# Bias tables stored in runs, GpSimd's masks ahead of its next loads, two weight splits moved to GpSimd and one moved forward in each projection

## The chip, the cores and the metric

The kernel runs on one core of a Trainium2 chip. The core has five engines that run side by side, each its own list of instructions in order: TensorE (PE, with its weight loads listed as PEld), VectorE (DVE), ScalarE (ACT), GpSimd (POOL) and SyncE (SP), and 16 DMA engines. Engines wait for one another by semaphores that the kernel sets by hand. The metric is the device time in microseconds (us); less is better.

## The reference

A trunk of two layers for 512 tokens of width 1024, in float32. Layer 0 mixes tokens by attention in a neighbourhood of an 8 x 64 grid, with a bias that depends on the relative position; layer 1 by attention in a sliding window. Each is followed by an MLP.

```python
h = rms_norm(x, mix_norm[i])
if i % N_MIXERS == 0:
    x = x + neighbourhood_attention(h, na_w_qkv[j], na_rpb[j], na_w_o[j])
else:
    x = x + sliding_window_gqa(h, swa_w_qkv[j], swa_sinks[j], t5_rel_table, swa_w_o[j])
h = rms_norm(x, mlp_norm[i])
x = x + squared_relu_mlp(h, mlp_w_in[i], mlp_w_out[i])
...
# in neighbourhood_attention, for every row r of queries
s = jnp.einsum('bchd,brckhd->bhcrk', q_r, k_win).astype(jnp.float32)
bias = jnp.transpose(rpb_c[:, dr], (0, 2, 1, 3))
s = s + bias[None].astype(jnp.float32)
```

## The kernel before

**Dense work.** All weights come as a stream of 180 chunks of 128 x 1024 floats (8 blocks of 128 x 128), through two buffers `w_raw`. Each product is made of three matmuls in a reduced format (L370 to L372): high part by high part, high by low, low by high. So every chunk is split before PE takes it: ACT casts it to its high part `w_hi` (L733), DVE subtracts that from `w_raw` to make the low part `w_lo` (`split_weights`, L997 to L1000). `w_split` counts the finished low parts; PE's `part` waits for it (L364), and SP loads chunk c into its buffer once the low part of chunk c - 2 is made (L252). Chunk c + 2 can be cast only when PE has used chunk c.

**Order.** Nothing is scheduled by a tool: each engine's order is that of the code in its block, and every wait is written out.

**Start of the first attention.** `rpb_pad` holds the relative bias, 16 heads in 16 partitions, 15 rows of 64 floats (31 of them used). For each of 16 query columns a shifted copy is stored to a DRAM table `rpb_dram`, even columns by SP (L268), odd ones by POOL (L290); a copy takes 48 of every 64 floats. When all are stored, POOL loads the bias of a pair of heads in 8 DMAs (`load_na_bias`, L298), two pairs being held at a time, and adds the window's mask, four instructions for each half of a pair (`masked_bias`, L310). DVE takes the result in `na_logits` (L1090), after its splits and after `nsink` (L1319), which waits for the sinks that POOL loads (L333). Then ACT makes exponents (L777) and normalises (L812), PE transposes (`na_transpose`, L463), ACT and DVE split the values, PE transposes the next values (L432), and so on.

**Output projections.** After each attention 8 chunks give 8 tiles of x. For k = 0 to 7 DVE adds tile k to x (L1146, L1155) and prepares it for the next norm with ACT (`finish_x`, `prepare_x`). `SPLIT_AFTER` says after which k both engines split which later chunk.

```python
SPLIT_AFTER = {0: 5, 2: 6, 5: 7, 6: 8, 7: 9}
...
    finish_x(norm, At(k))
    if k in SPLIT_AFTER:
        split_weights(At(ch + SPLIT_AFTER[k]))
```

**Start of an MLP.** PE runs two chunks while the norm's statistics are finished: PE sums squares (L420), ACT takes the root (L757) and casts the third chunk (`split_weights(At(c0 + 2))`), DVE takes the reciprocal (L1021), scales the first product (L1027) and only then makes the third chunk's low part (L999). From there a loop of two tiles a turn runs over 16 tiles.

Of the kernel before, what the change touches and what calls it, by code (L numbers as in the profile page):

```python
# [22 lines left out]
P = 128  # L23
# [18 lines left out]
BIASC = 48  # L42
RPB_R, RPB_C = 2 * ROWS - 1, 2 * NA_COLS - 1
PITCH = 64

# [21 lines left out]
SPLIT_AFTER = {0: 5, 2: 6, 5: 7, 6: 8, 7: 9}  # L67
# [31 lines left out]
def encoder(nc, xT, wstream, gains, rpb, sinks, rel_table, na_mask, onehot, out):  # L99
    t5_dram = nc.dram_tensor("t5_shifted", (QC, HEADS, T5_W), F32, kind="Internal").ap()  # L100
    rpb_dram = nc.dram_tensor("rpb_shifted", (QC, HEADS, RPB_R, BIASC), F32, kind="Internal").ap()

    with ExitStack() as ctx:
# [19 lines left out]
        bias = sb("bias_pairs", [P, 2, 2, BAND])  # L123
# [92 lines left out]

        last_square = probs[:, SEQ:2 * SEQ]
# [32 lines left out]
        def _(sp):  # L250
# [16 lines left out]
            for c in range(0, QC, 2):  # L267
                sp.dma_start(rpb_dram[c], rpb_pad[:, :, QC - 1 - c:QC - 1 - c + BIASC]).then_inc(rpb_stored, 16)  # L268
# [12 lines left out]
        def _(pool):  # L281
# [7 lines left out]
            for c in range(1, QC, 2):  # L289
                pool.dma_start(rpb_dram[c], rpb_pad[:, :, QC - 1 - c:QC - 1 - c + BIASC]).then_inc(rpb_stored_odd, 16)  # L290

            def load_na_bias(pair):

                heads = bass.ds((pair * 2).v, 2)
                if pair.a >= 2 or pair.b:
                    pool.wait_ge(bias_made, (pair * 2 + -2).v)
                for r in range(ROWS):
                    pool.dma_start(bias[QC * r:QC * (r + 1), pair.odd, :, :],  # L298
                                   rpb_dram[:, heads, ROWS - 1 - r:RPB_R - r, :].rearrange("c h r u -> c h (r u)")
                                   ).then_inc(na_bias_landed[pair.odd], 16)  # L300

            def masked_bias(pair, g):

                if g == 0:
                    pool.wait_ge(na_bias_landed[pair.odd], ((pair.half + 1) * (16 * ROWS)).v)
                if pair.a >= 1 or pair.b:
                    pool.wait_ge(logits_made, (pair * 2 + (g - 1)).v)
                for i in range(4):
                    rows, j = bias[:, pair.odd, i // 2, :].rearrange("p (r u) -> p r u", u=BIASC), 2 * g + i % 2
                    ins = nc.gpsimd.tensor_tensor(bias_m[:, g, i, :, :].rearrange("p c r -> p r c"),  # L310
                                                  rows[:, :, U0[j]:U0[j] + WC],
                                                  mask[:, j:j + 1, :].to_broadcast([P, ROWS, WC]), ALU.add)
                ins.then_inc(bias_made, 1)

            def load_t5_bias(pair):

                heads = bass.ds((pair * 2).v, 2)
                for a in range(P // QC):
                    at = P - QC - QC * a
                    pool.dma_start(bias[QC * a:QC * (a + 1), pair.odd, :, :], t5_dram[:, heads, at:at + BAND]  # L320
                                   ).then_inc(t5_bias_landed[pair.odd], 16)
# [10 lines left out]
            load_na_bias(At(1))  # L332
# [4 lines left out]
            masked_bias(At(0), 0)  # L337
            masked_bias(At(0), 1)
            with pool.Fori(0, PAIRS // 2 - 1) as i:
                for n in range(1, 3):  # L340
                    pair = At(n, 2, i)
                    load_na_bias(pair + 1)
                    masked_bias(pair, 0)
# [10 lines left out]
            for pair in range(2):  # L354
                load_t5_bias(At(pair))
                place_sinks(At(pair))
            with pool.Fori(1, PAIRS // 2) as i:
                for n in range(2):
# [4 lines left out]
                    place_sinks(pair)  # L363

# [631 lines left out]
        def _(dve):  # L996
# [209 lines left out]
            def mlp(ch, gr, ti, norm):  # L1206
                for half in range(2):
# [3 lines left out]
                    with dve.Fori(0, HALF // 2) as i:  # L1211
                        for n in range(2):
                            f = At(n, 2, i)
                            e = f + (ti + HALF * half)
                            scale_tile(f + c0, f + g0, e, 0.0, ALU.max)
                            split_weights(f + (c0 + 2))
                            tile_low(e, u_lo[:, f.v, :], u_hi[:, f.v, :])
# [240 lines left out]
```

## Time and profile before

| what | value |
|---|---|
| median of 3 runs | 1162.21 us (1161.75 to 1163.99) |
| the profiled execution's own time | 1161.89 us |
| its span, first to last instruction | 1160.2 us |
| DVE, ACT, POOL busy | 640.2, 506.6, 136.7 us |
| DMA moved | 106.73 MB, 92 GB/s over the span |

The page slices the span in 40 equal parts; in all of them but the first and the last PE is busy for 90% or more. A PE row's duration is modelled, and consecutive matmuls overlap: three of them start within 0.68 us, though each is shown with 0.39. What PE loses is therefore read from starts, not from durations.

### The profile page before, as it was taken

To read this page: it belongs to the slowest core of one execution; us is meant where nothing else is said; L and a number is where in the kernel's file an instruction comes from. 1 tells how busy PE (TensorE), PEld (TensorE's weight loads), DVE (VectorE), ACT (ScalarE), POOL (GpSimd) and SP (SyncE) were. 2 spreads that over 40 slices of the span, in tenths; PEclk is the share of its full clock that TensorE was granted. 3 is DMA by queue.
4 is the path that set the end of the run, shared out by engine and by line. 5 is a ranking of instruction groups with operands and counts; after the bars stand their busy time and mean duration, and the time that the engine had idled before them with its cause. 6 is when DMAs were issued, how large, how long until landed. Compare 5 with 4: busy or idle time off the path is not lost.

```text
span 1160.2 us, 16677 instructions
## 1 busy us (share of the span) xinstructions
PE 1136.2 (98%) x5610; PEld 933.9 (80%) x5610; DVE 640.2 (55%) x1020; ACT 506.6 (44%) x907; POOL 136.7 (12%) x243
## 2 busy tenths in 40 slices
PE   6999999999999999999999999999999999999996
PEld 4788888878888888888887788787888888888886
DVE  7687888665443234443445787766544223544335
ACT  6677776654341124342233666644433112433221
POOL 4744532230000000000000222100000000000000
PEclk9999999999999999999999999999999999999999
DMA  7322231242322322322322122122332232232222
GB/s 212 108 84 74 68 104 57 82 124 92 107 91 91 108 91 91 108 90 91 108 83 81 57 58 64 51 73 78 103 104 96 90 106 93 90 105 95 90 90 91
DMA packets 36850, 106.73 MB, mean 92 GB/s; under 512 B 8224, under 2 KB 10544, under 8 KB 36816
## 3 DMA queue, kind: packets, MB, share of 16 engines
q1 hardware_dynamic: 31680, 98.98, 26.1%
q0 software_dynamic: 4992, 7.29, 2.8%
q8 instruction: 20, 0.33, 0.1%
q14 instruction: 14, 0.11, 0.0%
q10 hardware_dynamic: 144, 0.02, 0.0%
HBM read 102.92 MB, written 3.34 MB: 92 GB/s over the span
## 4 chain that ended last, share of the span: by engine, by line
PE 91%; DVE 3%; SPq 1%; issue 1%; ACT 1%; POOL 1%; DMA 0%; DVEq 0%; ACTq 0%; POOLq 0%
PE acc L370 27%; PE acc L371 26%; PE acc L372 26%; PE s_ps L442 3%; PE om_ps L476 2%; PE pt_ps L641 2%; PE om_ps L472 1%; PE om_ps L500 1%; PE pt_ps L463 1%; SPq L268 1%; PE om_ps L432 1%; POOL bias_pairs L298 1%; PE s_ps L370 1%; PE s_ps L372 1%; PE s_ps L371 1%
## 5 line engine op out<-in xcount | busy, mean ns | idle before, releaser
L733 ACT CAST w_hi<-w_raw 128x1024 fp32r<-128x1024 f32 x180 | 189.1, 1050 | 405.1 <-PE acc L372 401.3
L370 PE MATMUL acc<-h_hi,w_hi 128*128 128x512 f32 x800 | 324.0, 405 | 10.7 <-DVE sqsum L1016 10.2
L372 PE MATMUL acc<-h_hi,w_lo 128*128 128x512 f32 x800 | 313.2, 391 | 0.0
L371 PE MATMUL acc<-h_lo,w_hi 128*128 128x512 f32 x800 | 313.1, 391 | 0.0
L999 DVE TENSOR_TENSOR w_lo<-w_raw,w_hi 128x1024 fp32r<-128x1024 f32 x180 | 223.2, 1240 | 144.1 <-ACT w_hi L733 143.7
L370 PE MATMUL acc<-u_hi,w_hi 128*128 128x512 f32 (+1 forms) x624 | 241.4, 387 | 0.9 <-DVE w_lo L999 0.9
L372 PE MATMUL acc<-u_hi,w_lo 128*128 128x512 f32 (+1 forms) x624 | 239.5, 384 | 0.0
L371 PE MATMUL acc<-u_lo,w_hi 128*128 128x512 f32 (+1 forms) x624 | 239.4, 384 | 0.0
L370 PEld LDWEIGHTS acc<-h_hi,w_hi 128*128 128x128 f32 x800 | 151.0, 189 | 50.0 <-issue 14.1
L372 PEld LDWEIGHTS acc<-h_hi,w_lo 128*128 128x128 f32 x800 | 151.0, 189 | 32.4
L371 PEld LDWEIGHTS acc<-h_lo,w_hi 128*128 128x128 f32 x800 | 151.5, 189 | 29.0 <-issue 1.2
L1027 DVE SCALAR_TENSOR_TENSOR scaled<-acc,rstd 128x512 f32<-128x512 f32 x90 | 62.0, 688 | 143.3 <-PE acc L372 142.6
L370 PEld LDWEIGHTS acc<-u_hi,w_hi 128*128 128x128 f32 x624 | 117.2, 188 | 26.1 <-DVE w_lo L999 2.3
L372 PEld LDWEIGHTS acc<-u_hi,w_lo 128*128 128x128 f32 x624 | 117.3, 188 | 23.4
L371 PEld LDWEIGHTS acc<-u_lo,w_hi 128*128 128x128 f32 x624 | 117.3, 188 | 22.3
L320 POOL DMA_DIRECT2D bias_pairs<-t_shifted x64 | 32.2, 505 | 463.7 <-ACT esink L925 454.4
L777 ACT ACTIVATE probs<-probs,nmax 128x256 f32<-128x256 f32 (+1 forms) x128 | 67.9, 532 | 38.4 <-DVE nmax L1090 38.4
L1146 DVE TENSOR_TENSOR x_res<-acc,x_res 128x512 f32 (+1 forms) x39 | 26.9, 690 | 101.7 <-PE acc L372 101.7
L1037 DVE TENSOR_TENSOR u_lo<-scaled,u_hi 128x512 f32 (+1 forms) x80 | 58.5, 732 | 12.6 <-ACT u_hi L769 12.2
L310 POOL TENSOR_TENSOR bias_masked<-bias_pairs,mask 128x256 f32<-128x256 f32 x64 | 52.3, 857 | 75.1 <-DVE nmax L1090 73.2
L743 ACT ACTIVATE h_hi<-x_res,gain 128x512 fp32r<-128x512 f32 (+1 forms) x32 | 23.1, 722 | 71.9 <-DVE x_res L1146 62.9
L769 ACT CAST u_hi<-scaled 128x512 f32 (+1 forms) x80 | 49.8, 622 | 9.7 <-DVE scaled L1027 2.5
(107 smaller groups left out, 999.1 us busy)
## 6 DMA issues: line engine op xcount, KB each, us to landing
w_raw<-in_wstream SPq DMA_DIRECT2D x180, 512.0 KB, 3.3
bias_pairs<-rpb_shifted POOLq DMA_DIRECT2D x64, 48.0 KB, 2.9
bias_pairs<-t_shifted POOLq DMA_DIRECT2D x64, 48.0 KB, 2.2
x_res<-in_xT SPq DMA_DIRECT2D x8, 256.0 KB, 4.6
out_y<-x_res SPq DMA_DIRECT2D x16, 128.0 KB, 1.8
t_shifted<-vT POOLq DMA_DIRECT2D x16, 31.0 KB, 2.1
rpb_shifted<-rpb_pad POOLq DMA_DIRECT2D x8, 45.0 KB, 5.1
rpb_shifted<-rpb_pad SPq DMA_DIRECT2D x8, 45.0 KB, 7.6
```

Of the source, the lines that this page charges most:

```text
L310: ins = nc.gpsimd.tensor_tensor(bias_m[:, g, i, :, :].rearrange("p c r -> p r c"), rows[:, :, U0[j]:U0[j] + WC], mask[:, j:j + 1, :].to_br ...
L320: pool.dma_start(bias[QC * a:QC * (a + 1), pair.odd, :, :], t5_dram[:, heads, at:at + BAND]).then_inc(t5_bias_landed[pair.odd], 16)
L370: nc.tensor.matmul(dst, a[0], b[0], start=start, stop=False)
L371: nc.tensor.matmul(dst, a[0], b[1], start=False, stop=False)
L372: return nc.tensor.matmul(dst, a[1], b[0], start=False, stop=stop)
L442: ins = nc.tensor.matmul(dst(hh), a[s, queries[0], queries[1]], b[s, keys[0], keys[1]], start=start, stop=stop)
L733: nc.scalar.copy(w_hi[:, c.odd, :], w_raw[:, c.odd, :]).then_inc(w_hi_made, 1)
L769: nc.scalar.copy(dst, src).then_inc(tile_hi, 1)
L777: return nc.scalar.activation(src, src, ACT.Exp, bias=nmax[:, slot, i:i + 1], scale=-1.0, accum_out=rsum[:, slot, i:i + 1])
L999: nc.vector.tensor_tensor(w_lo[:, c.odd, :], w_raw[:, c.odd, :], f32(w_hi[:, c.odd, :]), ALU.subtract).then_inc(w_split, 1)
L1027: nc.vector.scalar_tensor_tensor(out=dst, in0=order(acc[g.odd][:]), scalar=factor, in1=order(rstd[:]), op0=op, op1=ALU.mult).then_inc(acc_ ...
L1037: nc.vector.tensor_tensor(order[0](dst), order[1](scaled[:, e.odd, :]), order[0](f32(hi)), ALU.subtract).then_inc(tile_split, 1)
```

## The change

1. The DRAM table becomes one run of 944 floats for a query column and head (15 rows of 64, the last cut to 48) instead of 15 pieces of 48. A store takes it as one contiguous piece of each partition; a load takes 496 floats in a run (8 rows of 64, the last cut to 48) instead of 384. The buffer `bias_pairs` grows from 384 to 512 floats for a head.
2. POOL makes the mask of a pair's first half before it issues the loads of the next pair.
3. The low part of the third chunk of each MLP (chunks 34 and 118 of the stream) is made by POOL instead of DVE; DVE waits for it before the second tile. The loop over tiles has its first turn written out.
4. In the projections, chunk 7 is split after k = 4 instead of k = 5.

```diff
+RPB_RUN = (RPB_R - 1) * PITCH + BIASC
+BIAS_RUN = (ROWS - 1) * PITCH + BIASC
...
-SPLIT_AFTER = {0: 5, 2: 6, 5: 7, 6: 8, 7: 9}
+SPLIT_AFTER = {0: 5, 2: 6, 4: 7, 6: 8, 7: 9}
...
-    rpb_dram = nc.dram_tensor("rpb_shifted", (QC, HEADS, RPB_R, BIASC), F32, kind="Internal").ap()
+    rpb_dram = nc.dram_tensor("rpb_shifted", (QC, HEADS, RPB_RUN), F32, kind="Internal").ap()
...
-        bias = sb("bias_pairs", [P, 2, 2, BAND])
+        bias = sb("bias_pairs", [P, 2, 2, ROWS * PITCH])
...
+        def rpb_row(c):
+
+            return rpb_pad[:].rearrange("h r u -> h (r u)")[:, QC - 1 - c:QC - 1 - c + RPB_RUN]
...
-                sp.dma_start(rpb_dram[c], rpb_pad[:, :, QC - 1 - c:QC - 1 - c + BIASC]).then_inc(rpb_stored, 16)
+                sp.dma_start(rpb_dram[c], rpb_row(c)).then_inc(rpb_stored, 16)
...
-                pool.dma_start(rpb_dram[c], rpb_pad[:, :, QC - 1 - c:QC - 1 - c + BIASC]).then_inc(rpb_stored_odd, 16)
+                pool.dma_start(rpb_dram[c], rpb_row(c)).then_inc(rpb_stored_odd, 16)
...
-                    pool.dma_start(bias[QC * r:QC * (r + 1), pair.odd, :, :],
-                                   rpb_dram[:, heads, ROWS - 1 - r:RPB_R - r, :].rearrange("c h r u -> c h (r u)")
+                    pool.dma_start(bias[QC * r:QC * (r + 1), pair.odd, :, 0:BIAS_RUN],
+                                   rpb_dram[:, heads, PITCH * (ROWS - 1 - r):PITCH * (ROWS - 1 - r) + BIAS_RUN]
...
+            def split_weights(c):
+
+                pool.wait_ge(w_hi_made, c + 1)
+                pool.wait_ge(w_split, c)
+                nc.gpsimd.tensor_tensor(w_lo[:, c % 2, :], w_raw[:, c % 2, :], f32(w_hi[:, c % 2, :]),
+                                        ALU.subtract).then_inc(w_split, 1)
...
             load_na_bias(At(0))
-            load_na_bias(At(1))
...
             masked_bias(At(0), 0)
+            load_na_bias(At(1))
             masked_bias(At(0), 1)
...
+                    masked_bias(pair, 0)
                     load_na_bias(pair + 1)
-                    masked_bias(pair, 0)
                     masked_bias(pair, 1)
...
             for pair in range(2):
                 load_t5_bias(At(pair))
                 place_sinks(At(pair))
+            split_weights(CH_MLP0 + 2)
...
                     place_sinks(pair)
+            split_weights(CH_MLP1 + 2)
...
-                    with dve.Fori(0, HALF // 2) as i:
+
+                    def hidden(f, split=True):
+                        e = f + (ti + HALF * half)
+                        scale_tile(f + c0, f + g0, e, 0.0, ALU.max)
+                        if split:
+                            split_weights(f + (c0 + 2))
+                        tile_low(e, u_lo[:, f.v, :], u_hi[:, f.v, :])
+
+                    if half == 0:
+                        hidden(At(0), split=False)
+                        dve.wait_ge(w_split, c0 + 3)
+                    else:
+                        hidden(At(0))
+                    hidden(At(1))
+                    with dve.Fori(1, HALF // 2) as i:
                         for n in range(2):
...
+                            hidden(At(n, 2, i))
```

POOL's list at the start, before (L298 loads bias of pairs 0 and 1, L310 adds the mask; `x16` counts equal rows in a row):

```order
L290 DMA rpb_shifted<-rpb_pad 240x1x48 x8
L298 DMA bias_pairs<-rpb_shifted 16x2x384 x16
L333 DMA sink<-in_sinks 128x16
L334 DMA table<-in_rel_table 32x16
L335 DMA onehot_sb<-in_onehot 32x257
L310 TENSOR_TENSOR bias_masked<-bias_pairs,mask 128x8x32 x8
```

The same place in the changed kernel (L296, L304 and L316 are L290, L298 and L310 of before):

```order
L296 DMA rpb_shifted<-rpb_pad 16x944 x8
L304 DMA bias_pairs<-rpb_shifted 16x2x496 x8
L345 DMA sink<-in_sinks 128x16
L346 DMA table<-in_rel_table 32x16
L347 DMA onehot_sb<-in_onehot 32x257
L316 TENSOR_TENSOR bias_masked<-bias_pairs,mask 128x8x32 x4
L304 DMA bias_pairs<-rpb_shifted 16x2x496 x8
L316 TENSOR_TENSOR bias_masked<-bias_pairs,mask 128x8x32 x4
```

A store went from 240 pieces of 48 to 16 of 944, and the 8 loads of pair 1 went from ahead of the sinks to behind the first half's mask.

DVE's list from the fifth tile of the first output projection on, before (L1146 adds a tile to x, L1010 and L1016 prepare it for the norm, L999 is a weight split, here chunk 7's):

```order
L1010 SCALAR_TENSOR_TENSOR h_lo<-x_res,gain,h_hi 128x512
L1016 TENSOR_TENSOR sqsum<-sqsum,probs 128x512
L1146 TENSOR_TENSOR x_res<-acc,x_res 128x512
L1010 SCALAR_TENSOR_TENSOR h_lo<-x_res,gain,h_hi 128x512
L1016 TENSOR_TENSOR sqsum<-sqsum,probs 128x512
L999 TENSOR_TENSOR w_lo<-w_raw,w_hi 128x1024
L1146 TENSOR_TENSOR x_res<-acc,x_res 128x512
```

The same in the changed kernel (L1161, L1025, L1031, L1014 for L1146, L1010, L1016, L999):

```order
L1025 SCALAR_TENSOR_TENSOR h_lo<-x_res,gain,h_hi 128x512
L1031 TENSOR_TENSOR sqsum<-sqsum,probs 128x512
L1014 TENSOR_TENSOR w_lo<-w_raw,w_hi 128x1024
L1161 TENSOR_TENSOR x_res<-acc,x_res 128x512
L1025 SCALAR_TENSOR_TENSOR h_lo<-x_res,gain,h_hi 128x512
L1031 TENSOR_TENSOR sqsum<-sqsum,probs 128x512
L1161 TENSOR_TENSOR x_res<-acc,x_res 128x512
```

Chunk 7's split went ahead of the addition and preparation of tile 5.

DVE's list at the start of the first MLP, before (the reciprocal of the norm, the loop's entry, the first tile's scaling, the third chunk's split):

```order
L1021 RECIPROCAL rstd<-rstd 128x512
L1211 UNCONDITIONAL_BRANCH
L1211 ISA
L1026 REGISTER_ALU
L1027 SCALAR_TENSOR_TENSOR scaled<-acc,rstd 128x512
L998 REGISTER_ALU
L999 TENSOR_TENSOR w_lo<-w_raw,w_hi 128x1024
```

The same in the changed kernel, down to the fourth chunk's split:

```order
L1036 RECIPROCAL rstd<-rstd 128x512
L1042 SCALAR_TENSOR_TENSOR scaled<-acc,rstd 128x512
L1052 TENSOR_TENSOR u_lo<-scaled,u_hi 128x512
L1042 SCALAR_TENSOR_TENSOR scaled<-acc,rstd 128x512
L1014 TENSOR_TENSOR w_lo<-w_raw,w_hi 128x1024
```

The third chunk's split left DVE's list; the first split that DVE makes here is the fourth chunk's, behind the second tile's scaling.

## Rows read from the trace of the kernel before

**Rows 1.** The page: busy time of engines, and two groups of instructions.
```profile
PE 1136.2 (98%) x5610; PEld 933.9 (80%) x5610; DVE 640.2 (55%) x1020; ACT 506.6 (44%) x907; POOL 136.7 (12%) x243
...
L999 DVE TENSOR_TENSOR w_lo<-w_raw,w_hi 128x1024 fp32r<-128x1024 f32 x180 | 223.2, 1240 | 144.1 <-ACT w_hi L733 143.7
```
**Rows 2.** Waits of PE: who <- for whom: us in total, times, longest.
```profile
PE acc L370 <- DVE sqsum L1016: 10.2, 4, 8.2
PE pt_ps L463 <- ACT probs L812: 1.9, 1, 1.9
PE acc L370 <- DVE w_lo L999: 1.4, 4, 0.5
```
**Rows 3.** Timeline of PE, first attention step, then second (start, us, ..., [idle before <-releaser]).
```profile
41.66 1.09 PE L463 MATMUL pt_ps<-ident,probs 128*128 128x128 f32 x8 [1.87 <-ACT probs L812]
42.85 1.06 PE L432 MATMUL om_ps<-ident,vT 128*128 128x128 f32 x4
...
46.41 0.40 PE L372 MATMUL acc<-h_hi,w_lo 128*128 128x512 f32 x1
...
67.69 0.66 PE L432 MATMUL om_ps<-ident,vT 128*128 128x128 f32 x4
...
69.76 0.39 PE L372 MATMUL acc<-h_hi,w_lo 128*128 128x512 f32 x1
```
**Rows 4.** Windows: PE, PEld, DVE, ACT, POOL busy (count), granted clock, DMA.
```profile
42.96:46.37 3.41, 3.41 (x18) 2.73 (x19) 1.08 (x4) 2.89 (x4) 3.07 (x6) 0.50 0.35 77
...
230.00:250.00 20.00, 19.53 (x87) 15.85 (x85) 15.71 (x23) 11.20 (x16) 13.28 (x28) 1.00 0.51 140
```
**Rows 5.** Timeline of DVE before the first logits.
```profile
35.20 0.71 DVE L1319 TENSOR_SCALAR nsink<-sink 128x16 f32<-128x16 f32 x1
36.76 0.43 DVE L1090 CUSTOM_DVE_ANT_0 probs<-s_ps,bias_masked 128x256 f32<-128x256 f32 x1 [0.85 <-issue]
```
**Rows 6.** DVE's two splits at 33.8 and 48.9, beside masks: ns min/median/max.
```profile
L999 DVE TENSOR_TENSOR w_lo<-w_raw,w_hi x2: 1451/2259/3067, 33.8 to 48.9; 128x1024 fp32r<-128x1024 f32 x2
```
**Rows 7.** Timeline of POOL: bias loads of two pairs, masks of the first.
```profile
21.29 8.01 POOL L298 DMA_DIRECT2D bias_pairs<-rpb_shifted  x16 [9.74 <-DMA rpb_shifted<-rpb_pad]
...
32.76 6.61 POOL L310 TENSOR_TENSOR bias_masked<-bias_pairs,mask 128x256 f32<-128x256 f32 x8 [1.88 <-DMA sink<-in_sinks]
```
**Rows 8.** The page's DMA issues: count, KB, median us to landing.
```profile
rpb_shifted<-rpb_pad SPq DMA_DIRECT2D x8, 45.0 KB, 7.6
```
**Rows 9.** Timelines of PE, ACT, DVE around chunk 7, first output projection.
```profile
245.83 0.39 PE L372 MATMUL acc<-u_hi,w_lo 128*128 128x512 f32 x1
...
247.27 0.39 PE L372 MATMUL acc<-u_hi,w_lo 128*128 128x512 f32 x1
...
240.23 0.62 ACT L744 ACTIVATE probs<-x_res 128x512 f32<-128x512 f32 x1
...
242.16 0.68 DVE L1146 TENSOR_TENSOR x_res<-acc,x_res 128x512 f32<-128x512 f32 x1
...
245.43 1.21 DVE L999 TENSOR_TENSOR w_lo<-w_raw,w_hi 128x1024 fp32r<-128x1024 f32 x1
```
**Rows 10.** Timelines of PE, ACT, DVE around the first MLP's third chunk.
```profile
263.13 0.39 PE L372 MATMUL acc<-h_hi,w_lo 128*128 128x512 f32 x1
...
263.81 0.39 PE L372 MATMUL acc<-h_hi,w_lo 128*128 128x512 f32 x1
...
265.01 0.39 PE L372 MATMUL acc<-h_hi,w_lo 128*128 128x512 f32 x1
...
258.79 1.06 ACT L733 CAST w_hi<-w_raw 128x1024 fp32r<-128x1024 f32 x1
...
258.82 3.35 DVE L1021 RECIPROCAL rstd<-rstd 128x512 f32<-128x512 f32 x1 [1.86 <-ACT rstd L757]
...
263.10 1.22 DVE L999 TENSOR_TENSOR w_lo<-w_raw,w_hi 128x1024 fp32r<-128x1024 f32 x1
```
**Rows 11.** All POOL's masks: ns min/median/max, first and last start.
```profile
L310 POOL TENSOR_TENSOR bias_masked<-bias_pairs,mask x64: 730/750/1757, 32.8 to 189.9; 128x256 f32<-128x256 f32 x64
```

More of the change, by code:

```diff
@@ L308, in masked_bias @@
                 for i in range(4):
-                    rows, j = bias[:, pair.odd, i // 2, :].rearrange("p (r u) -> p r u", u=BIASC), 2 * g + i % 2
+                    rows, j = bias[:, pair.odd, i // 2, :].rearrange("p (r u) -> p r u", u=PITCH), 2 * g + i % 2
                     ins = nc.gpsimd.tensor_tensor(bias_m[:, g, i, :, :].rearrange("p c r -> p r c"),
@@ L319, in load_t5_bias @@
                     at = P - QC - QC * a
-                    pool.dma_start(bias[QC * a:QC * (a + 1), pair.odd, :, :], t5_dram[:, heads, at:at + BAND]
+                    pool.dma_start(bias[QC * a:QC * (a + 1), pair.odd, :, 0:BAND], t5_dram[:, heads, at:at + BAND]
                                    ).then_inc(t5_bias_landed[pair.odd], 16)
@@ L1210, in mlp @@
                         reciprocal_deviation(norm)
-                    with dve.Fori(0, HALF // 2) as i:
-                        for n in range(2):
[L1213 to L1217, printed above, removed]
+                    def hidden(f, split=True):
[11 more added lines that the diff above has]
+                    with dve.Fori(1, HALF // 2) as i:
+                        for n in range(2):
+                            hidden(At(n, 2, i))
                     if half == 1:
```

## The prediction

> **What bounds the kernel.** I read the page first: PE is busy for 1136.2 of 1160.2 us [rows 1], so a change can win only what PE loses, some 24 us, and whatever it loses to its clock. The table of PE's waits says where that is. 10.2 us go to the first norm, where ACT and DVE prepare x tile by tile; nothing in the change touches those. Two other lines are what the change is about: one wait of 1.9 us for ACT's normalised probabilities, and four waits for a low part of weights, 1.4 us in all and 0.5 at most [rows 2]. The timelines put the first at 41.66, in the first attention step [rows 3], and the four at chunk 7 of each projection [rows 9] and at the third chunk of each MLP [rows 10]. The windows add a cost that no table of waits shows: from 42.96 to 46.37, right behind the 1.87 us wait, the granted clock is 0.50, that is 1.2 of 2.4 GHz [rows 4].
>
> **Bias and masks (parts 1 and 2).** PE's transposes at 41.66 wait for a chain that begins with DVE's first logits at 36.76 [rows 3, 5]. DVE was free 0.85 us earlier, when `nsink` ended at 35.91 [rows 5]; it waited for POOL's mask. POOL had issued 16 loads (8.01 us) and fetched the sinks before the masks began at 32.76 [rows 7]. Now 8 of the loads, half of 8.01 or 4.0 us, come behind the first mask: it begins at about 28.8 and, at half of 6.61 us, ends at 32.1. That holds if the stores land no sooner. They should: SP's store took 7.6 us to land in the median [rows 8] in 240 small pieces, now 16 pieces of 944 floats. I cost the runs themselves at nothing, since the bias is no longer last either way; the larger loads (496 floats for 384) hide behind POOL's slack. The loads of later pairs start one mask (half of 6.61, 3.3 us) later within a step of some 25 us (42.85 to 67.69 [rows 3]), and none of PE's later waits [rows 2] is for them.
>
> What is late next is DVE's own list: a split, `nsink`, the logits. The split beside the masks took 1451 ns [rows 6] where the mean is 1240 [rows 1], so `nsink` begins 0.21 earlier, at 34.99. `nsink` works on 16 floats a partition and took 0.71 beside the masks [rows 5]; bounds 0 and 0.71, I take 0.2, since the masks should be over by then. Logits at 35.2 instead of 36.76: **1.5 us**. Bounds: 0.85 (the second half's mask still lies beside split and `nsink`, and only the wait for POOL goes) and 1.87 (all of PE's wait). With 1.5, a wait of some 0.4 us is left on PE.
>
> A wait of 0.4 us should not cost the clock: the longest of the waits for low parts, 0.5 us [rows 2], lies in a stretch with clock 1.00 [rows 4]. With the clock at full, the way from the transposes of v (L432) to the dense part's third matmul takes 69.76 - 67.69 = 2.07 us, as in the next step, and not 46.41 - 42.85 = 3.56 [rows 3]: **1.5 us** more. Bounds: 0 and 1.5. Part sum 3.0.
>
> One risk lies on the way: earlier masks fall beside other DVE splits. The two of rows 6 took 1.45 and 3.07 us for 1.24. Cost between 0 and 1.8 us, once; I take 0, since the split of a chunk is made while PE is still in the chunk before, and the 3.07 us one ended no wait in rows 2.
>
> **Chunk 7 (part 4).** Three matmuls start within 263.81 - 263.13 = 0.68 us [rows 10]. Around chunk 7 the third start after 245.83 comes at 247.27, 1.44 later [rows 9]: 0.76 us lost, with the restart. DVE reached the split only at 245.43, behind all of tile 5. Now ACT ends tile 4 at 240.23 + 0.62 = 240.85 and casts chunk 7 in 1.06 us [rows 9, 10]; PE has used chunk 5 by then, 24 starts or 5.4 us ahead of 246.06. DVE makes the split in place of the addition at 242.16 [rows 9] and is done by 243.4; PE wants it at 245.83 + 0.23 = 246.06. Behind the moved split stand tile 5's addition, ACT's two passes over it and DVE's two; they come 1.2 us later, and DVE reaches tile 6's addition when it did before, because the split that stood there is gone. PE needs the accumulator of tile 5 at 246.06 too, and its addition ends near 244. SP's next weight load is released earlier. Gain between 0 and 0.76 in each of two projections; I take all: **1.5 us**.
>
> **Third MLP chunk (part 3).** The third start after 263.81 comes at 265.01 instead of 264.49 [rows 10]: 0.52 us lost, twice. DVE begins the split at 263.10 because the reciprocal holds it from 258.82 for 3.35 us, though ACT's cast ended at 258.79 + 1.06 = 259.85 [rows 10]. POOL is idle there and begins at 259.85. Its price is in no row: from below DVE's 1.24 [rows 1], from above four times the slowest mask, 4 x 1.757 = 7.0, for four times the elements; I take four times the median mask, 4 x 0.750 = 3.0 [rows 11], the same operation on the same engine. It ends at 262.85, and PE wants it at 264.04: 1.2 us to spare. DVE's wait for it, before the second tile, holds nothing, since DVE is then still with the first tile. **1.0 us** for both MLPs.
>
> The Trainium skill speaks against this part (GPSIMD Engine Reference, Engine selection): two-input elementwise work belongs on VectorE, GpSimd being about twice as slow. By that rule alone the swap would lose about as much as a split costs on DVE, some 1.2 us in each MLP, and the sum would be 2 instead of 5.5. The rows say that here it is the start that counts: POOL may be 4.2 us at it before PE notices.
>
> **Sum.** 3.0 + 1.5 + 1.0 = 5.5 us off the profiled execution's 1161.89: 1156.4. The median of the three runs is 0.3 us above that execution, so the forecast for a median is 1156.4 to 1156.7; I give 1156.4. About 0.2%, 2.3 us, is what a measurement of this kernel can tell from no change.
>
> **Rivals.**
> - *The clock still falls.* The wait shrinks to 0.4 us, but other short waits lie beside it and the half-speed stretch stays: 4.0 us gained, 1157.9. For it: nothing between 0.5 and 1.87 us shows where the clock gives way. Against: the 0.5 us wait at full clock. 8%.
> - *Masks still beside DVE.* The second mask lands on the split and `nsink`; 0.85 us instead of 3.0, since the wait of 1.0 that is left then also costs the clock: 3.4 gained, 1158.5. For it: the times of POOL's second mask hang on when the stores land. 7%.
> - *POOL held off.* POOL gets to its operands only when DVE's reciprocal is over at 262.17; 3.0 later it is 265.2, against 264.32 before: 0.85 lost twice instead of 0.5 gained twice, 2.8 gained in all, 1159.1. For it: split and mask slow each other [rows 6]. The same page (Specifications) has GpSimd share its SBUF interfaces with VectorE, in contention with instructions of two SBUF inputs or a two-port mode; the reciprocal has one input. 6%.
> - *Slower than before.* POOL's split runs at the slowest mask's rate, 7.0 us: it ends at 266.9, 2.6 us later than DVE's did, in each MLP, and a wait of nearly 3 us costs the clock as the 1.87 one did, 1.5 each. 3.0 + 1.5 - 5.2 - 3.0 = 3.7 lost, 1165.6. It decides from where POOL ends 0.75 us later than DVE did, a split of 5.2 us. Against: 64 masks with a median at 0.750 and a minimum at 0.730. 4%.
> - *The stores are cut small all the same* and land no sooner: the sum stays, as shown above; it is inside the forecast.
>
> **How the numbers follow.** The forecast has 72%; 3% are left for what I have not named, without a sign. Its own range is 1155.5 (all of 1.87) to 1157.5 (one of the projections or MLPs gives nothing). To leave out no more than 2 in 10 the range reaches to 1159.0, which takes in the first two rivals and nearly the third, and down to 1155.0. Faster by over 0.2% means below 1159.9: the forecast and the first three rivals, 93%, less something for sizes that I have bounded badly: 0.89. Slower: the fourth rival, 0.04. Within 0.2%: 0.07.
>
> **What would show it.** Right: no wait above 0.5 us between 35 and 50 us, clock 1.00 there, no wait for a low part among PE's waits, a POOL subtraction of about 3 us that begins while DVE's reciprocal runs. Wrong: a wait of PE for POOL's subtraction or for the accumulator behind it (that part's term fails), clock 0.50 near 43 us (second term of the first part), logits later than 35.5 (the first), or a new wait for low parts at chunk 8, where DVE's list is now tighter.

## The result and the profile after

The changed kernel takes 1156.38 us (median of 4 runs, 1155.68 to 1156.83) against 1162.12 us of the kernel before beside it (4 runs): ratio 0.9943, interval [0.9931, 0.9954]. In a later comparison it took 1156.66 against 1163.25: 0.9947 [0.9933, 0.9961]. The prediction was 1156.4. The profiled span fell from 1160.2 to 1155.1 us, and that is the difference that the rows below explain. The medians differ by more, 5.7 us: the profiled execution of the kernel before, 1161.89, is one of its shortest (23 later ones lie between 1161.82 and 1164.86).

The page of the changed kernel; its lines answer to [rows 1]. DVE gave two splits to POOL (178 for 180).

```profile
PE 1133.4 (98%) x5610; PEld 932.7 (81%) x5610; DVE 637.7 (55%) x1018; ACT 506.5 (44%) x907; POOL 140.1 (12%) x245
...
L1014 DVE TENSOR_TENSOR w_lo<-w_raw,w_hi 128x1024 fp32r<-128x1024 f32 x178 | 219.9, 1235 | 144.5 <-ACT w_hi L748 143.8
```

PE's waits in the changed kernel (who <- for whom: us in total, times, longest), for [rows 2]. The four waits for low parts are gone; the one for normalised probabilities (L827 now) is 0.9 instead of 1.9.

```profile
PE acc L385 <- DVE sqsum L1031: 10.4, 4, 8.2
...
PE pt_ps L478 <- ACT probs L827: 0.9, 1, 0.9
```

PE's timeline in the changed kernel. The first three rows answer to those at 41.66, 42.85 and 46.41 of [rows 3], the next two to 245.83 and 247.27 of [rows 9], the last three to those of [rows 10].

```profile
40.71 1.09 PE L478 MATMUL pt_ps<-ident,probs 128*128 128x128 f32 x8 [0.89 <-ACT probs L827]
41.90 0.66 PE L447 MATMUL om_ps<-ident,vT 128*128 128x128 f32 x4
...
43.96 0.39 PE L387 MATMUL acc<-h_hi,w_lo 128*128 128x512 f32 x1
...
243.48 0.39 PE L387 MATMUL acc<-u_hi,w_lo 128*128 128x512 f32 x1
...
244.16 0.39 PE L387 MATMUL acc<-u_hi,w_lo 128*128 128x512 f32 x1
...
260.01 0.39 PE L387 MATMUL acc<-h_hi,w_lo 128*128 128x512 f32 x1
...
260.69 0.39 PE L387 MATMUL acc<-h_hi,w_lo 128*128 128x512 f32 x1
...
261.37 0.39 PE L387 MATMUL acc<-h_hi,w_lo 128*128 128x512 f32 x1
```

Subtracting these starts from those of the same matmuls before gives how far ahead the change is: 0.95 us at the transposes, 46.41 - 43.96 = 2.45 at the third matmul of the dense part, 247.27 - 244.16 = 3.11 behind chunk 7 (2.35 ahead of it: 0.76 won), 265.01 - 261.37 = 3.64 behind the third MLP chunk (3.12 ahead of it: 0.52 won). The second layer repeats the last two. The three starts at chunk 7 and at the third MLP chunk are now 0.68 us apart, as anywhere else. The sum is 2.45 + 2 x 0.76 + 2 x 0.52 = 5.0, the 5.1 by which the span fell.

DVE's timeline in the changed kernel, for [rows 5, 9, 10]: first attention step, chunk 7, first MLP.

```profile
32.77 1.21 DVE L1042 SCALAR_TENSOR_TENSOR vT<-acc,rstd 128x512 f32<-128x512 f32 x1 [1.01 <-PE acc L387]
33.87 1.40 DVE L1014 TENSOR_TENSOR w_lo<-w_raw,w_hi 128x1024 fp32r<-128x1024 f32 x1
35.18 0.72 DVE L1344 TENSOR_SCALAR nsink<-sink 128x16 f32<-128x16 f32 x1
35.81 0.41 DVE L1105 CUSTOM_DVE_ANT_0 probs<-s_ps,bias_masked 128x256 f32<-128x256 f32 x1
...
239.80 1.22 DVE L1014 TENSOR_TENSOR w_lo<-w_raw,w_hi 128x1024 fp32r<-128x1024 f32 x1
...
255.70 3.35 DVE L1036 RECIPROCAL rstd<-rstd 128x512 f32<-128x512 f32 x1 [1.85 <-ACT rstd L772]
```

POOL's timeline in the changed kernel, for [rows 7].

```profile
19.80 4.01 POOL L304 DMA_DIRECT2D bias_pairs<-rpb_shifted  x8 [9.13 <-DMA rpb_shifted<-rpb_pad]
...
26.69 4.05 POOL L316 TENSOR_TENSOR bias_masked<-bias_pairs,mask 128x256 f32<-128x256 f32 x4 [1.30 <-DMA sink<-in_sinks]
30.68 4.01 POOL L304 DMA_DIRECT2D bias_pairs<-rpb_shifted  x8
34.70 6.01 POOL L316 TENSOR_TENSOR bias_masked<-bias_pairs,mask 128x256 f32<-128x256 f32 x8
...
256.81 2.39 POOL L325 TENSOR_TENSOR w_lo<-w_raw,w_hi 128x1024 fp32r<-128x1024 f32 x1 [13.93 <-ACT w_hi L748]
```

DVE no longer waits for POOL before the logits (no bracket behind 35.81). But POOL's second mask, from 34.70, lies beside the split and `nsink`, which take 1.40 and 0.72 us. The subtraction of the third MLP chunk (2.39 us) runs beside the reciprocal, which takes 3.35 us as before.

Windows of the changed kernel (columns as in [rows 4]): the clock behind the wait is full, but a stretch at 18 to 22 us has half the speed (mean 0.57). The kernel before has that stretch in its profile too (0.63 over the same window), so the two profiles can be compared.

```profile
18.00:22.00 4.00, 3.60 (x8) 2.23 (x8) 1.05 (x2) 0.89 (x2) 2.20 (x5) 0.57 0.58 174
...
42.00:44.00 2.00, 2.00 (x19) 1.61 (x20) 0.75 (x2) 2.00 (x3) 2.00 (x5) 1.00 0.50 133
```

### The profile page after: what moved, and what is told of

Same layout as the page of the kernel before. It is cut to its first block, busy times and chain, and to the rows that moved or that the text cites. A ratio compares the mean times of both kernels' runs of the same rounds, so it can differ in the third digit from the quotient of the medians.

```text
span 1155.1 us, 16639 instructions
## 1 busy us (share of the span) xinstructions
PE 1133.4 (98%) x5610; PEld 932.7 (81%) x5610; DVE 637.7 (55%) x1018; ACT 506.5 (44%) x907; POOL 140.1 (12%) x245
## 3 DMA queue, kind: packets, MB, share of 16 engines
q1 hardware_dynamic: 29888, 99.09, 25.5%
q0 software_dynamic: 4992, 8.32, 2.9%
## 4 chain that ended last, share of the span: by engine, by line
PE 96%; DVE 2%; ACT 1%; issue 1%; DMA 0%; DVEq 0%; ACTq 0%
PE acc L385 28%; PE acc L387 27%; PE acc L386 27%; PE s_ps L457 3%; PE om_ps L491 2%; PE pt_ps L656 2%; PE om_ps L515 1%; PE om_ps L487 1%; PE pt_ps L478 1%; PE om_ps L447 1%; PE s_ps L385 1%; PE s_ps L386 1%; PE s_ps L387 1%; DVE sqsum L1031 0%; PE om_ps L435 0%
## 5 line engine op out<-in xcount | busy, mean ns | idle before, releaser
L1014 DVE TENSOR_TENSOR w_lo<-w_raw,w_hi 128x1024 fp32r<-128x1024 f32 x178 | 219.9, 1235 | 144.5 <-ACT w_hi L748 143.8
L387 PEld LDWEIGHTS acc<-h_hi,w_lo 128*128 128x128 f32 x800 | 150.7, 188 | 32.1
L1161 DVE TENSOR_TENSOR x_res<-acc,x_res 128x512 f32 (+1 forms) x39 | 26.9, 691 | 99.5 <-PE acc L387 99.5
L316 POOL TENSOR_TENSOR bias_masked<-bias_pairs,mask 128x256 f32<-128x256 f32 x64 | 53.9, 880 | 82.5 <-DVE nmax L1105 81.2
```

The source lines that it names most:

```text
L387: return nc.tensor.matmul(dst, a[1], b[0], start=False, stop=stop)
L1014: nc.vector.tensor_tensor(w_lo[:, c.odd, :], w_raw[:, c.odd, :], f32(w_hi[:, c.odd, :]), ALU.subtract).then_inc(w_split, 1)
```

## The experiments

The kernel before took 1163.29, 1163.25 and 1162.95 us (23, 9 and 20 runs) beside the three groups of experiments: e1 to e4, then r_after_again and e5 to e7, then p12, p3, d2 and d4. A ratio is formed from all executions of a kernel and of the kernel before in its group, so it is not the quotient of the two medians.

| run | what | median us | ratio to before, interval |
|---|---|---|---|
| e1_order_only | before + part 2 | 1158.98 | 0.9964 [0.9951, 0.9976] |
| e2_runs_only | before + part 1 | 1160.50 | 0.9975 [0.9965, 0.9984] |
| e3_chunk7_only | before + part 4 | 1161.25 | 0.9986 [0.9977, 0.9996] |
| e4_pool_split_twice | change, POOL subtracts twice | 1158.69 | 0.9967 [0.9955, 0.9980] |
| r_after_again | the change | 1156.66 | 0.9947 [0.9933, 0.9961] |
| e5_mask_after_nsink | change, second mask behind `nsink` | 1155.09 | 0.9930 [0.9916, 0.9944] |
| e6_nsink_later | change, `nsink` a step later | 1156.11 | 0.9932 [0.9918, 0.9945] |
| e7_logits_first | e6, logits ahead of the split | 1154.24 | 0.9924 [0.9911, 0.9938] |
| p12_runs_and_order | before + parts 1 and 2 | 1159.31 | 0.9970 [0.9961, 0.9980] |
| p3_mlp_chunk_only | before + part 3 | 1162.06 | 0.9992 [0.9984, 1.0001] |
| d2_two_casts | e7, two casts more on ACT | 1155.91 | 0.9940 [0.9927, 0.9953] |
| d4_four_casts | e7, four casts more on ACT | 1156.21 | 0.9947 [0.9935, 0.9960] |

### Which part brings what

**Order alone**, e1:

```diff
             load_na_bias(At(0))
-            load_na_bias(At(1))
...
             masked_bias(At(0), 0)
+            load_na_bias(At(1))
             masked_bias(At(0), 1)
...
-                    load_na_bias(pair + 1)
                     masked_bias(pair, 0)
+                    load_na_bias(pair + 1)
```

> The kernel before with the mask ahead of the next loads, and nothing else (stores still in pieces of 48). Theory O (the order alone makes the first part's gain; the runs add nothing): the first mask begins at about 28.9 and ends by 32.2, the second lies behind 36 and so clear of DVE's split and nsink; logits at 35.2, a wait of PE of 0.3 to 0.4 us before the transposes instead of 1.87, clock 1.00 there: 3.0 us off, about 1159.1. Rival R (the runs are what matters, since without them the bias is still late): logits at 36.3 or later, wait 1.4 or more, clock 0.50 again, less than 0.5 us off.

The time fell by 0.36%, 4.2 us [2.8, 5.7]. The profiled execution shows less of the expected mechanism than the time: POOL's timeline of this kernel has the loads begin at 22.96 and the masks at 31.50, not near 28.8, and the timeline of PE has a wait of 2.08 us, longer than before; yet the window behind it has full clock. Two things account for that. The stores and the sinks landed later (POOL waited 11.80 and 2.94 us for them, 9.74 and 1.88 before), so the masks begin only 1.26 us earlier than before, and the transposes follow them, 1.24 us earlier (40.42 for 41.66). And this execution has no half-speed stretch at 18 to 22 us, so PE arrives earlier, at 38.34, and waits longer.

```profile
22.96 4.03 POOL L298 DMA_DIRECT2D bias_pairs<-rpb_shifted  x8 [11.80 <-DMA rpb_shifted<-rpb_pad]
...
31.50 3.83 POOL L310 TENSOR_TENSOR bias_masked<-bias_pairs,mask 128x256 f32<-128x256 f32 x4 [2.94 <-DMA sink<-in_sinks]
```
```profile
40.42 1.09 PE L463 MATMUL pt_ps<-ident,probs 128*128 128x128 f32 x8 [2.08 <-ACT probs L812]
```
```profile
42.00:46.00 4.00, 4.00 (x28) 3.16 (x26) 2.76 (x11) 4.00 (x11) 4.00 (x8) 1.00 0.02 6
```

**Runs alone**, e2: the lines of the diff with `RPB_RUN`, `BIAS_RUN`, `PITCH` and `rpb_row`, nothing else.

> The kernel before with the contiguous stores and loads, and nothing else (order, chunk 7 and third chunk as before). Stores land 1.5 us sooner as in the changed kernel, so the masks begin at about 31.3 and the first is done before 35.2. Theory O: that alone also takes away DVE's wait for POOL, but split and nsink stay beside the masks: logits at 35.9, PE waits 0.9 to 1.0, clock stays full: 2.4 us off, about 1159.7. Rival R2 (both edits are needed): first mask done only after 35.9, clock falls, less than 1 us off.

0.25%, 2.9 us [1.9, 4.1], where the prediction had "nothing". In its profile PE's wait is 1.57 us (1.87 before), POOL's masks begin at 32.35 instead of 32.76, and the clock behind the wait is 1.00. But of the 1.9 us that PE is ahead of the kernel before, 1.4 are gone again at 58: DVE's split at 47.46 lies beside eight masks in a row and takes 4.14 us (3.07 in [rows 6]), and PE waits 0.11 us at 51.66 for the split itself and 0.81 for what stands behind it, each time with a restart. DVE's and PE's timelines of e2:

```profile
47.46 4.14 DVE L1012 TENSOR_TENSOR w_lo<-w_raw,w_hi 128x1024 fp32r<-128x1024 f32 x1
```
```profile
58.24 1.21 PE L513 MATMUL om_ps<-pt_parts,v_parts 128*128 128x256 f32 x8 [0.81 <-DVE pt_parts L1060]
```

e3, in the old order too, shows the same (4.15 and 0.84 us; 1.7 us ahead, then 0.3). So with the old order an execution that keeps its clock gives 1.4 us back within one step. Its span is only 0.4 us shorter than before's; why the medians differ by more this pair of profiles does not tell.

**Both**, p12: e2 with e1's lines.

> The kernel before with parts 1 and 2 alone (stores and loads in runs, the first mask ahead of the next loads); projections and MLPs as before. Theory (the prediction, corrected by the trace of the change): the transposes come about 0.95 us earlier and the half-speed stretch behind them is gone, some 2.5 us in all, ratio near 0.998. Rival: in the kernel before POOL's mask sets when the transposes start, so that a slow or a fast start of PE (the half-speed stretch at 18 to 22 us, which some executions have and some haven't) makes no difference there; once DVE sets it, an execution without that stretch is about 1.5 us shorter. Then the median falls by more than the profile's 2.5 us, to between 3 and 4.5 us, near 1159, and the times fall in two groups some 1.5 us apart.

0.30%, 3.5 us [2.3, 4.5]. So the two are no sum: order alone has the same gain within the intervals, since both work on the same wait and the same stretch behind it. In its profile the transposes come 1.54 us earlier than before, PE is 3.04 us ahead at the third matmul of the dense part, and 2.5 are left at the end: the split of the second step takes 2.82 us and PE waits 0.41 for `pt_parts`. The interval holds the expectation's 2.5 and its rival's 3 to 4.5. Two groups of times 1.5 us apart are not there (eight of nine lie between 1158.08 and 1159.60, one at 1162.47); the rival is not shown by this run.

**Chunk 7**, e3: only `SPLIT_AFTER` with `4: 7` for `5: 7`.

> The kernel before with the projection's chunk 7 split behind tile 4, and nothing else. Theory: both waits at chunk 7 go, 0.76 us each, 1.5 us off, about 1160.6. Rival (tile 5, now 1.2 us later, holds something behind it): less than 0.8 us off, and a new wait of PE at chunk 8 or in the norm's first chunk.

0.14%, 1.6 us [0.5, 2.7]; PE's waits at chunk 7 are gone, those of 0.25 and 0.24 at the third MLP chunk stay. The prediction's 1.5 lies inside the interval, and the trace has no wait left there.

**Third MLP chunk**, p3: before with POOL's `split_weights` and the loop's first turn written out.

> The kernel before with part 3 alone (GpSimd makes the low part of the third chunk of each MLP). Theory: no wait of PE for that chunk, POOL's subtraction near 2.4 us, 1.0 to 1.1 us less in all, ratio near 0.999; the first attention as before, with a wait of 1.5 to 2.1 us at the transposes. Rival (GpSimd's slower subtraction gives back what its earlier start wins): no change, and a wait of PE for POOL's low part.

0.08%, 0.9 us [-0.1, 1.9]: too small for the times to show alone. The trace does: POOL's subtraction takes 2.39 us, no wait for the third chunk is left, and at each of the two places PE gains 0.52 us on the kernel before (third start behind the last matmul of the second chunk: 0.68 us instead of 1.20). The sum of p12, e3 and p3 is 6.0, the change's own 6.2 to 6.6 by its ratios.

### What POOL's price may be

**The subtraction twice**, e4, the first time into a half of `bias_masked` that nothing uses then:

```diff
                 pool.wait_ge(w_split, c)
+                spare = bias_m[:].rearrange("p g i c r -> p (g i c r)")[:, CHUNK * (c // 100):CHUNK * (c // 100 + 1)]
+                nc.gpsimd.tensor_tensor(spare, w_raw[:, c % 2, :], f32(w_hi[:, c % 2, :]), ALU.subtract)
                 nc.gpsimd.tensor_tensor(w_lo[:, c % 2, :], w_raw[:, c % 2, :], f32(w_hi[:, c % 2, :]),
                 ...
```

> The changed kernel, in which POOL makes the third chunk's subtraction once into an unused buffer before the real one, so that the low part is ready after 4.8 us instead of 2.39. Theory S (POOL has until PE asks, about 4.1 us after it starts): PE waits 0.65 us and loses 0.75 with the restart in each MLP, clock stays full: 1.5 us slower than the changed kernel, about 1157.9. Rival C (GpSimd beside DVE slows DVE's reciprocal or scaling): these take longer than 3.35 and 0.69 us, and the loss is over 2 us. Rival N (something else than the low part decides, such as the accumulator): no loss.

Its POOL timeline, and PE's waits:

```profile
255.79 2.39 POOL L326 TENSOR_TENSOR bias_masked<-w_raw,w_hi 128x1024 f32<-128x1024 f32 x1 [13.90 <-ACT w_hi L750]
258.15 2.38 POOL L327 TENSOR_TENSOR w_lo<-w_raw,w_hi 128x1024 fp32r<-128x1024 f32 x1
```
```profile
PE acc L387 <- POOL w_lo L327: 1.2, 2, 0.6
```

With 4.74 us from the first's start to the second's end PE waits 0.61 us, twice. So POOL may take 4.1 us before PE notices, as the prediction had it (4.2), and has 1.7 us to spare. With the restart each place loses 0.88 us by the starts (the third start comes 1.56 us behind the last matmul of the second chunk, 0.68 in the change), 1.8 in all, where 1.5 was expected; by the medians, from two comparisons, it is 2.0. The reciprocal and the scaling keep their 3.35 and 0.69 us beside POOL. DVE's next instruction, the low part of the first tile, takes 0.98 instead of 0.69 beside POOL's second subtraction.

POOL's 2.39 us are 1.96 times DVE's 1.22. The Trainium skill (GPSIMD Engine Reference, Engine selection) gives about twice as slow for two inputs and says to use VectorE: its price agrees with the trace, its choice doesn't hold here, where DVE is held by the reciprocal until 259.05 and POOL is done at 259.20, before DVE could have begun a split behind its scaling.

### What is left of the wait

**The second mask held back**, e5:

```diff
             load_na_bias(At(1))
+            pool.wait_ge(nsink_made, 1)
             masked_bias(At(0), 1)
```

> The changed kernel, in which POOL makes the second mask of the first pair only when DVE's nsink is done, so that no mask lies beside DVE's split and nsink. Theory M (the masks beside them cost the missing 0.6 us): split 1.24 instead of 1.40, nsink 0.2 instead of 0.72, logits at 35.2, PE waits 0.3 instead of 0.9: 0.6 us off the changed kernel, about 1155.8. Rival (nsink is slow by itself, or POOL's DMA issue holds it): nsink stays at 0.7, logits at 35.6 or later, 0.2 us off or nothing.

DVE's timeline of e5:

```profile
34.10 1.23 DVE L1015 TENSOR_TENSOR w_lo<-w_raw,w_hi 128x1024 fp32r<-128x1024 f32 x1
35.24 0.17 DVE L1345 TENSOR_SCALAR nsink<-sink 128x16 f32<-128x16 f32 x1
35.31 0.42 DVE L1106 CUSTOM_DVE_ANT_0 probs<-s_ps,bias_masked 128x256 f32<-128x256 f32 x1
```

With POOL silent the split takes 1.23 instead of 1.40 us and `nsink` 0.17 instead of 0.72, and the logits begin at 35.31. PE's wait is 0.17 us. That is the prediction's picture (35.2). But POOL does nothing at all here from 33.24, when its loads are issued, to 35.49, so this run does not separate the masks from the issuing of the loads, which its rival names.

Two other profiles do. In r_after_again (the change once more) the second half's mask begins only at 35.31, behind `nsink`, and POOL is issuing loads; in e4, whose first attention is the same, likewise. DVE's `nsink` and POOL's list, r_after_again first, then e4:

```profile
33.65 0.72 DVE L1344 TENSOR_SCALAR nsink<-sink 128x16 f32<-128x16 f32 x1
31.29 4.01 POOL L304 DMA_DIRECT2D bias_pairs<-rpb_shifted  x8
35.31 2.85 POOL L316 TENSOR_TENSOR bias_masked<-bias_pairs,mask 128x256 f32<-128x256 f32 x4
...
33.57 0.17 DVE L1346 TENSOR_SCALAR nsink<-sink 128x16 f32<-128x16 f32 x1
31.57 4.01 POOL L304 DMA_DIRECT2D bias_pairs<-rpb_shifted  x8
35.60 2.84 POOL L316 TENSOR_TENSOR bias_masked<-bias_pairs,mask 128x256 f32<-128x256 f32 x4
```

With no mask beside it `nsink` takes 0.72 us once and 0.17 once; p12 has 0.72 in the same position. So masks are not needed to hold it: POOL's issuing of loads can do it too, and need not. The split is different: beside the loads alone it took 1.22 to 1.23 us in these three profiles.

**`nsink` a step later**, e6 (its call moved behind that of the first attention step), and **logits ahead of the split**, e7, on top of it:

```diff
+            na_step(At(1), before=False)
             ...
-            na_step(At(1), before=False)
...
+                    if not before:
+                        split_weights(At(CH_NA + 4))
...
-                split_weights(c + 4 if dense else At(CH_NAO + 3))
+                if attend:
+                    split_weights(c + 4 if dense else At(CH_NAO + 3))
```

> The changed kernel with nsink moved behind the first attention step. Theory M: the split keeps its 1.40 us beside the mask, logits follow it at 35.2: 0.6 us off, about 1155.8. Rival (a DVE instruction with two operands in SBUF can be held by the masks as long as nsink was): the split grows to 2 us and the logits stay near 35.8, nothing off.

> As the one with nsink later, and in the first step DVE also takes the split of chunk 4 behind the first logits. Theory (DVE's list is the last thing late): logits at 34.0, exponents at 35.15 when ACT's table is loaded instead of 36.6, PE's wait before the transposes goes: 0.9 to 1.0 us off the changed kernel, about 1155.4. Rival (chunk 4's low part is then late): PE waits for it at the dense part near 43 us, or for SP's next weights later, and nothing is won.

In e6 the logits begin at 35.00 and PE waits for nothing at the transposes; the split took 1.23 us, not the expected 1.40, though a mask lay beside 0.6 us of it. In e7 they follow `vT` at once; DVE's timeline of e7, at the first and the second step:

```profile
32.52 0.42 DVE L1105 CUSTOM_DVE_ANT_0 probs<-s_ps,bias_masked 128x256 f32<-128x256 f32 x1
...
33.91 1.27 DVE L1014 TENSOR_TENSOR w_lo<-w_raw,w_hi 128x1024 fp32r<-128x1024 f32 x1
...
44.44 2.38 DVE L1014 TENSOR_TENSOR w_lo<-w_raw,w_hi 128x1024 fp32r<-128x1024 f32 x1
```

e7 has the lowest median here, 1154.24 us, though its interval overlaps those of e5 and e6. By the medians e5, e6 and e7 are 1.6, 0.6 and 2.4 us below the change beside them (expected 0.6, 0.6, and 0.9 to 1.0), with intervals that overlap the change's, so it is the traces that tell them apart. Not all is kept in e7: POOL's next masks (from 44.90) now lie beside a split, which takes 2.38 us, and PE waits 0.65 us at 54.31 for DVE's `pt_parts`, as in e2.

### What the wait costs in clock

The change twice: in r_after_again's profile the early half-speed stretch is missing (clock 1.00 at 18 to 22 us), and its transposes come 1.55 us earlier than in the first profile, with a shorter wait:

> The changed kernel once more, for comparison with the next three on one chip: 5.7 us off before, about 1156.4; logits at 35.8, PE waits 0.9 us before the transposes, clock 1.00 from about 22 us on.

```profile
39.16 1.09 PE L478 MATMUL pt_ps<-ident,probs 128*128 128x128 f32 x8 [0.70 <-ACT probs L827]
```

p3's first attention is that of the kernel before, and its profile has no early stretch either. PE comes early, at 42.52 - 4.12 = 38.40 instead of 39.79, and gains nothing by it: it waits for the masks, which POOL began at 34.60. And here the clock falls. PE's timeline and a window of p3:

```profile
42.52 1.97 PE L472 MATMUL pt_ps<-ident,probs 128*128 128x128 f32 x8 [4.12 <-ACT probs L821]
```
```profile
42.52:44.28 1.76, 1.76 (x8) 1.76 (x9) 1.29 (x2) 0.41 (x1) 1.19 (x3) 0.50 0.44 87
```

Then a wait was made on purpose: d2 and d4 are e7 with two and four casts ahead of ACT's first normalisation.

```diff
                 act.wait_ge(den_made, (unit + 1).v)
+                for n in range(4 if unit.a == 0 and unit.b == 0 else 0):
+                    nc.scalar.copy(u_hi[:, 12 + n, :], x[:, n, :])
```

> The version with the logits ahead of the split (e7), and two casts more on ScalarE ahead of the first normalisation (into tiles that nothing uses then), each about 0.55 us; the transposes had some 0.5 us of slack. Theory (a short wait costs itself alone): wait of PE near 0.6 us at the transposes, clock 1.00 behind it, time 0.6 us over e7's 1154.2, near 1154.9. Rival (any wait there costs the clock): half speed behind it, 0.6 + 1.5, near 1156.4.

> The same with four casts, some 2.2 us: wait of PE of 1.7 to 1.9 us at the transposes, as long as in the kernel before. Theory of the prediction (a wait of that length costs the clock, 1.5 us more): clock 0.50 behind it, 1.8 + 1.5 = 3.3 us over e7's 1154.2, near 1157.5. Rival (the length of the wait doesn't decide: e1 waited 2.08 us in its profile and kept clock 1.00): clock 1.00, 1.8 us over e7's, near 1156.0.

d2 waited 0.45 us and took 1.7 us more than e7 by the medians, which come from two comparisons; its transposes start 0.58 us later than e7's (38.88 for 38.30), so its median says more than its trace. d4 waited 1.49 us, less than meant, and took 2.0 us more by the medians (2.7 by the ratios, whose intervals overlap), for transposes 1.60 later:

```profile
39.90 1.09 PE L478 MATMUL pt_ps<-ident,probs 128*128 128x128 f32 x8 [1.49 <-ACT probs L829]
```

The clock behind it is 1.00 in both profiles: there a wait of 1.49 us cost itself and no half-speed stretch. It may have cost one in other executions of d4: three of the five took 1156.05 to 1156.21 with a mean granted clock of 0.997 or 0.998, the other two 1157.10 and 1157.54 with 0.996 and 0.995. Put in order, the waits at this place in the profiles and the clock behind them are: 0.45 (d2), 0.70 (r_after_again, p12), 0.89 (the change), 1.49 (d4), 1.55 (e3) and 1.57 (e2), all at 1.00; 1.87 (before) at 0.50; 2.08 (e1) at 1.00; 4.12 (p3) at 0.50. Up to 1.57 it held in each profile, but the length alone does not decide, since 2.08 kept what 1.87 lost. What else decides stays open.

## Why the prediction was right

**Sum and parts.** 5.5 us were predicted, 5.1 are in the two profiles, and 5.7 between the medians; 1156.4 was met. That it was met so closely is in part luck: the sum started from a short execution of the kernel before, and the two ratios put the gain at 6.6 us [5.3, 8.0] and 6.2 [4.5, 7.8]. Term by term:

| term | predicted | measured in the traces |
|---|---|---|
| logits earlier, shorter wait | 1.5 | 0.95 |
| clock behind the wait | 1.5 | 1.50 (2.45 - 0.95) |
| chunk 7, both projections | 1.5 | 1.5 |
| third MLP chunk, both MLPs | 1.0 | 1.0 to 1.1 |

**The term that was mis-sized** is the first, at the step "bounds 0 and 0.71, I take 0.2, since the masks should be over by then": `nsink` took 0.72, the split before it 1.40 for 1.24, and the logits came at 35.81 instead of 35.2. In the profiled execution the masks were not over. The prediction had the first mask from 28.8 to 32.1, the loads behind it and so the second mask from 36.1; measured are 26.69 to 30.74 and 34.70, onto the split and `nsink`. The first mask came 2.1 us sooner than worked out because the stores did (POOL's loads begin at 19.80 for 21.29) and the sinks (1.30 us of waiting for 1.88). That is the first half of the rival "masks still beside DVE", to which the prediction gave 7%, at nearly its price (0.95 for 0.85). Its second half, the fallen clock, did not come. But the reason behind the 0.2 is also incomplete: in r_after_again and p12 the masks were clear of `nsink`, and it took 0.72 beside the issuing of POOL's loads. e5 shows that POOL's work costs this, since without any the 0.17 are there; what in that work holds `nsink`, and why e4 was spared, stays open. Of the signs that it had listed, "logits later than 35.5" came, and "no wait above 0.5 us between 35 and 50 us" failed with 0.89.

**The clock term** came out at its size, but the reason given was only half good. The prediction took 0.5 us as harmless and 1.87 as harmful and counted on a wait of 0.4. The wait was 0.89 and harmless, and so were 1.49 to 1.57. And in the kernel before the stretch is no fixed cost: e3, whose first attention is the same program, had none, but gave 1.4 back to the split beside the masks. So the 1.5 are what two profiles differ by, not what every execution gains. The mean granted clock that is on record for each execution says that the difference is no chance of two profiles: it is 0.996 or more in 13 of 73 executions with the old first attention (before, e3, p3), and in 60 of 65 with part 1 or part 2 in it. It does not say where in the execution the clock fell. p12, over 9 and 20 runs, puts both terms of this part at 3.5 us [2.3, 4.5], which holds the predicted 3.0.

**Masks beside other splits** were put at 0, bounds 0 and 1.8, "since the 3.07 us one ended no wait". In the change's first profile that split takes 1.57 us and ends no wait either. But the reason is weak: in other executions of the same first attention PE waits for DVE's work beside those masks for 0.16 (r_after_again) and 1.12 us (e4, where the split took 1.19 us and the low part behind it, `u_lo`, 3.51). The old order was no better, with 4.14 us.

**The runs at nothing.** With the order changed they show no gain of their own (p12 3.5, e1 4.2, intervals that overlap); alone they gave 2.9. The reason given, that the bias is no longer last, held for the change and not for e2, where DVE still waits 0.16 us for the mask. And in the change the sooner stores made up most of what moved the second mask onto `nsink`. As to the stores, the page's DMA issues of the changed kernel [rows 8] show none sooner in the median, with 31% more bytes:

```profile
rpb_shifted<-rpb_pad SPq DMA_DIRECT2D x8, 59.0 KB, 8.0
```

The last one does come sooner: POOL waited 8.7 to 9.5 us for them in the ten profiles with runs and 9.7 to 11.8 in the four with pieces, and it issued its own eight in 3.85 us instead of 4.52. The section on the change has a store go from 240 pieces to 16, which holds for SP's stores alone: by the pages SP's queue (q1) moved 29888 packets instead of 31680, 8 x 224 fewer, and POOL's (q0) 4992 in both; the traces have POOL's stores in pieces of 2880 bytes before. The Trainium skill (DMA: Bandwidth & Descriptors, Specifications) wants at least 512 bytes in a transfer for full rate; SP's pieces of 48 floats, 192 bytes, are below it. Going to 3776 bytes moved the median landing from 7.6 to 8.0 us, so here the size of the pieces did not set it; what does, no run shows.

**Chunk 7 and the MLP** went as worked out. DVE's split ended at 241.02, 2.7 us before PE took the chunk at 243.71, no wait showed at chunk 8, and POOL's price of 3.0 was 2.39, inside slack of 4.2, so its error cost nothing. The rivals "POOL held off" and "slower than before" fall with the same row: POOL began at 256.81, 2.24 us ahead of the end of the reciprocal, and took 2.39. One sum in the prediction is off: its own range starts at 1155.5 for a shorter wait by all of 1.87, but 0.37 more than the 1.5 taken gives 1156.0. No chance rests on the difference.

## What to carry to other kernels

When a wait goes away, look at what else moves into the gap: here POOL no longer made DVE wait, but its work beside DVE made DVE slower, and half a microsecond of the forecast was lost to a neighbour. Check a cause on every profile that has it: one run without masks seemed to convict them, and two profiles without masks beside `nsink` had the same delay. A slow engine may be the right one if it can begin sooner; find by how much it may be late before its price matters, as with the doubled subtraction. And a half-speed stretch in one profile is not yet a cost of the kernel: look whether a second execution of the same instructions has it.

## What was not expected of the hardware

- A 128x16 operation of DVE (`nsink`) takes 0.17 us alone (e5) and 0.72 beside POOL's masks (before, the change, e1, e2, e3); beside POOL's issuing of loads it took 0.72 in r_after_again and p12 and 0.17 in e4. A split takes 1.22 alone and beside that issuing, and 1.21 to 4.15 beside masks. Where it took 1.21 (p12, at 28.15) the masks gave way instead, with 1.77 and 1.66 us for 0.75. POOL's subtraction and DVE's reciprocal left each other at 2.39 and 3.35.
- The half-speed stretch at 18 to 22 us is in some executions and not in others of the same kernel. Where DVE follows PE to the logits (the change) its absence brought the transposes 1.55 us forward; where DVE waits for POOL's masks (p3) it brought nothing. The times of e5 and e6 lie in two groups, 1154.7 to 1155.1 and 1156.1 to 1156.4, which such a stretch would explain. The mean clocks on record fit (0.996, 0.996, 0.996, 0.996 and 0.997 in the slower group, 0.997 or 0.998 in the faster), but only the slower group was profiled.
